# Moving the activation tiles to 256 bytes off the weight rings, and reordering three products of a weight tile

### Which function is being tuned?

```python
proj = rms_norm(h, pre_norm_g[l]) @ w_in[l]          # layer 1
y = mix @ w_out[l]
h = h + rms_norm(y, post_norm_g[l])
...
z = rms_norm_2(x, norm_g) @ w_in                      # layers 2 and 3
q = (rms_norm_2(cq, q_norm_g) @ w_q_up)               # layer 2
kv = (rms_norm_2(ckv, kv_norm_g) @ w_kv_up)
...
return x + (o * jax.nn.silu(gate)) @ w_out
```

### What does the change do?

The filler behind C now brings what follows to the same place modulo 512 as RES, instead of to a multiple of 128. And in three of the four helpers the second and the third product of a tile change places: wh·xh, wl·xh, wh·xl.

```diff
--- before.py
+++ after.py
@@ -59,6 +59,7 @@
 NPROJ = 62
 ARENA = 17088
 LINE = 128
+PAGE = 512
 SCRATCH = 1024
 EXTRA = 7
 
@@ -184,7 +185,7 @@
         self.XHT, self.XLT = ([x[:, c, :] for c in range(KT)] for x in (self.XH, self.XL))
         at.append(aligned(nc))
         self.C = self.sb("C", [P, nconst])
-        self.fill_line("PAD_C")
+        self.fill_line("PAD_C", PAGE, at[0])
         self.CR = nc.alloc_sbuf_tensor_at("CR", [P, 3, T], F32R, offset=at[3] + 4 * cc["bones"][0])
         self.PRM = self.sb("PRM", [P, 2 * P])
         at.append(aligned(nc))
@@ -225,9 +226,9 @@
         x = self.AR[:, 24 * T:30 * T].rearrange("p (n t) -> p n t", t=T)
         return x[:, 0:TB, :], x[:, TB, :], x[:, TB + 1, :]
 
-    def fill_line(self, name):
-
-        gap = -((self.nc.sbuf_base + 31) // 32 * 32) % LINE
+    def fill_line(self, name, unit=LINE, like=0):
+
+        gap = (like - (self.nc.sbuf_base + 31) // 32 * 32) % unit
         if gap:
             self.sb(name, [P, gap // 4])
 
@@ -559,8 +560,8 @@
         for c in range(nk) if part is None else range(nk // parts * part, nk // parts * (part + 1)):
             wh, wl = high[:, c, :], low[:, c, :]
             mm(out, wh, xh[k0 + c], start=(start and c == 0), stop=False)
-            mm(out, wh, xl[k0 + c], start=False, stop=False)
-            last = mm(out, wl, xh[k0 + c], start=False, stop=(stop and c == nk - 1))
+            mm(out, wl, xh[k0 + c], start=False, stop=False)
+            last = mm(out, wh, xl[k0 + c], start=False, stop=(stop and c == nk - 1))
         if part in (None, parts - 1):
             last.then_inc(self.s_used, 1)
 
@@ -575,8 +576,8 @@
                     pe.wait_ge(self.s_low, n + 1)
                 wh, wl = self.shaped(self.high, n)[:, c, :], self.shaped(self.low, n)[:, c, :]
                 mm(bank[:, :], wh, xh[k0 + c], start=(start and c == 0), stop=False)
-                mm(bank[:, :], wh, xl[k0 + c], start=False, stop=False)
-                last = mm(bank[:, :], wl, xh[k0 + c], start=False, stop=(stop and c == nk - 1))
+                mm(bank[:, :], wl, xh[k0 + c], start=False, stop=False)
+                last = mm(bank[:, :], wh, xl[k0 + c], start=False, stop=(stop and c == nk - 1))
                 if c == nk - 1:
                     last.then_inc(self.s_used, 1)
 
@@ -589,8 +590,8 @@
         for c in range(nk):
             wh, wl = high[:, c, at:at + P], low[:, c, at:at + P]
             mm(out, wh, xh[k0 + c], start=(c == 0), stop=False)
-            mm(out, wh, xl[k0 + c], start=False, stop=False)
-            last = mm(out, wl, xh[k0 + c], start=False, stop=(c == nk - 1))
+            mm(out, wl, xh[k0 + c], start=False, stop=False)
+            last = mm(out, wh, xl[k0 + c], start=False, stop=(c == nk - 1))
         return last
 
     def tokens(self, pe, n, bank, blocks, xh, xl, k0, start=True, stop=True):
```

### Where does the old version spend its time?

One profiled execution on the slowest core, in us unless ns is written; L12 is line 12 of the kernel. 1 busy time (PEld: TensorE's weight loads), 2 busy tenths in 40 slices (PEclk: granted clock), 3 DMA queues, 4 the chain that ended last, 5 costly groups with the idle time before them and its releaser, 6 DMA issues. The chain is left out here.

```text
span 3156.6 us, 51865 instructions
## 1 busy us (share of the span) xinstructions
PE 3120.8 (99%) x21457; PEld 2548.4 (81%) x21457; DVE 1762.2 (56%) x3081; ACT 1274.1 (40%) x2328; POOL 192.9 (6%) x154
## 2 busy tenths in 40 slices
PE   8999999999999999999999999999999999999999
PEld 6877777777778778788888888888888888888787
DVE  4335555555666744644457776335556656665822
ACT  4124343433444422523346665323334434443421
POOL 0000000001011101000001010110000000000000
PEclk9999999999999999999999999999999999999999
DMA  8423333332232353343331113433223223332452
GB/s 254 120 80 91 90 87 97 98 115 58 68 97 70 113 168 102 107 111 101 107 104 54 54 58 121 150 114 111 83 85 102 90 78 100 94 94 76 165 158 83
DMA packets 494640, 324.25 MB, mean 103 GB/s; under 512 B 27195, under 2 KB 449694, under 8 KB 494407
## 3 DMA queue, kind: packets, MB, share of 16 engines
q1 hardware_dynamic: 494374, 320.94, 34.2%
q10 hardware_dynamic: 32, 0.01, 0.0%
HBM read 276.05 MB, written 44.85 MB: 102 GB/s over the span
## 5 line engine op out<-in xcount | busy, mean ns | idle before, releaser
L561 PE MATMUL PS<-XH,WHT 128*128 128x512 f32 (+1 forms) x2224 | 896.8, 403 | 4.3 <-issue 1.7
L549 DVE TENSOR_TENSOR WLT<-AR,WHT 128x1024 fp32r<-128x1024 f32 (+1 forms) x430 | 526.7, 1231 | 662.8 <-ACT WHT L543 662.4
L563 PE MATMUL PS<-XH,WLT 128*128 128x512 f32 (+1 forms) x2224 | 875.8, 394 | 0.0
L543 ACT ACTIVATE WHT<-AR 128x1024 fp32r<-128x1024 f32 (+1 forms) x430 | 447.4, 1043 | 605.0 <-PE PS L563 477.2
L562 PE MATMUL PS<-XL,WHT 128*128 128x512 f32 (+1 forms) x1712 | 675.2, 394 | 0.0
L561 PEld LDWEIGHTS PS<-XH,WHT 128*128 128x128 f32 (+1 forms) x2224 | 417.3, 188 | 105.7 <-issue 9.3
L563 PEld LDWEIGHTS PS<-XH,WLT 128*128 128x128 f32 (+1 forms) x2224 | 416.7, 187 | 99.3
L562 PE MATMUL PS<-ARR,WHT 128*128 128x512 f32 x1024 | 397.6, 388 | 0.0
L562 PEld LDWEIGHTS PS<-XL,WHT 128*128 128x128 f32 (+1 forms) x1712 | 321.4, 188 | 74.5 <-issue 4.3
L562 PEld LDWEIGHTS PS<-ARR,WHT 128*128 128x128 f32 x1024 | 192.3, 188 | 41.2 <-issue 0.2
L561 PE MATMUL PS<-XL,WHT 128*128 128x512 f32 x512 | 201.6, 394 | 0.3 <-issue 0.3
(11 more groups left out here) (512 smaller groups left out, 5186.2 us busy)
## 6 DMA issues: line engine op xcount, KB each, us to landing
AR<-b_w_in SPq DMA_DIRECT2D x128, 512.0 KB, 3.9
AR<-w_in SPq DMA_DIRECT2D x122, 512.0 KB, 3.8
AR<-a_w_in SPq DMA_DIRECT2D x48, 512.0 KB, 4.4
AR<-w_out SPq DMA_DIRECT2D x32, 512.0 KB, 4.2
AR<-a_w_out SPq DMA_DIRECT2D x32, 512.0 KB, 3.9
AR<-b_w_out SPq DMA_DIRECT2D x32, 512.0 KB, 4.0
proj_scratch<-AR SPq DMA_DIRECT2D x33, 256.0 KB, 2.0
residual_scratch<-RES SPq DMA_DIRECT2D x8, 1024.0 KB, 6.4
```

What stands on the lines that cost most here:

```text
L543: self.nc.scalar.activation(self.shaped(self.high, n), self.shaped(self.raw, n), ACT.Copy).then_inc(self.s_high, 1)
L549: self.nc.vector.tensor_tensor(self.shaped(self.low, n), self.shaped(self.raw, n), f32(self.shaped(self.high, n)), ALU.subtract).then_inc( ...
L561: mm(out, wh, xh[k0 + c], start=(start and c == 0), stop=False)
L563: last = mm(out, wl, xh[k0 + c], start=False, stop=(stop and c == nk - 1))
```

### How long did it take before?

| what | before |
|---|---|
| median of three runs | 3156.47 us (3155.53 to 3157.28) |
| the profiled execution, its own time | 3158.37 us |
| its span, first to last instruction | 3156.6 us |
| TensorE busy | 3120.8 us, 99% |
| VectorE, ScalarE, GpSimd busy | 56%, 40%, 6% |
| mean granted TensorE clock | 0.999 |

### What did the forecast say?

TensorE, busy 99% of the span, was taken to bound the kernel. Gains of 33.4 and 5.5 us, less 2.4 and 1.5, took 35.0 off the profiled 3158.37 us; with 1.9 down to the median, 3122 us, range 3106 to 3158.

### Did it help?

Faster: a run takes 0.89% less time than it did.

The changed kernel takes 3128.02 us (median; 3127.14 to 3131.32) beside 3156.88 us for the kernel before on the same chip: a ratio of 0.9911, with a 95% interval of 0.9894 to 0.9928, so 28.9 us less. The profiled execution of after took 3128.86 us, its span 3127.1 us.

A forecast was written before the change was run, and what follows sets the result against it.

The forecast's parts named there:

- TensorE's step as the only lever: Whole kernel: TensorE is busy 99% of the span, so time moves hardly unless its step gets shorter.
- The reading rule: The three products of a weight tile: the step is the mean time of one product less 162 ns.
- The padding, 227 ns for a settled stream: 512-column products, all at distance 256: step 227 ns, from 232.4 in layers 1 and 2, 228.8 in layer 3.
- first rival: Three products at distance 256: the stream does not settle, steps of 230 ns, 3145 us; chance 0.20.
- Layer 3, 5.5 us: Layer 3's 3,072 products: steps fall from 228.8 to 227 ns, saving 5.5 us.
- Layers 1 and 2, 33.4 us less 2.4 and 1.5, so 29.5: 6,192 products gain 33.4 us; less 2.4 for idle time (632 to 1106 us), 1.5 for settling, 8 ns a run.
- The order, 0: Exchanging second and third product in the helpers: worth 0, with 6 us kept for the range.
- fourth rival: Neighbouring products sharing weights do cost: order adds 6 us, steps of 226 another 9, 3107 us; chance 0.08.
- Other pairs, 0: L605 to L607, L915, L935, other operand pairs whose distance moves: 0, with 4 us either way as a bound.
- The sum: Whole kernel: 35.0 us less than the profiled 3158.37 us, so 3123.4, as a median 3122 us; chance 0.50.
- second rival: Three products: nothing changes, offset does not matter as SBUF read ports are independent; 3156 us, chance 0.10.
- third rival: Three products: steps settle on a longer 233.2 ns throughout, losing 18.5 us, 3175 us; chance 0.12.

The follow-up runs named there:

- run 3: The changed kernel with the filler 256 bytes longer, so XH, XL and RESR stand at distance 0 from the weight rings: 3130.26 us, ratio 0.9915.
- run 2: The kernel before with only the new product order, its filler unchanged (distance 128): 3158.40 us beside 3157.78, ratio 1.0003.
- run 4: The changed kernel with the filler 384 bytes longer, so XH, XL and RESR stand 384 from the weight rings: 3157.48 us, ratio 0.9999.
- run 1: The changed kernel with the products back in the old order, so the padding alone against the kernel before: 3129.23 us, ratio 0.9909.
- run 8: The changed kernel, filler 256 bytes longer and a 128-byte pad between rings (high ring at distance 0, low at 384): 3156.12 us, ratio 0.9992.
- run 12: The layout of run 8, with the six products of two neighbouring tiles ordered high, high, low, low, high, high: 3166.32 us beside 3155.93.
- 32, 96, 192 and 224: Distances in bytes of XH, XL and RESR from the rings; changed kernel, filler 224, 160, 64, 32 bytes longer: 3169.86, 3176.19, 3178.72, 3174.60 us.
- run 5: The changed kernel with the filler 64 bytes longer, so XH, XL and RESR stand 192 from the weight rings: 3178.72 us, ratio 1.0065.

### Why was the prediction right?

**TensorE's step as the only lever**: right. Nothing waits that didn't, and the time follows the step.

**The reading rule** (step = mean of one − 162): right at the settled level, a median of 389 and a step of 226.7. Lines of after, min/median/max:

```profile
L564 PE MATMUL PS<-XL,WHT x1712: 387/389/628, 47.1 to 2102.0; 128*128 128x512 f32 x189, 128*24 128x512 f32 x2
...
L564 PE MATMUL PS<-ARR,WHT x1024: 387/389/398, 2108.1 to 3121.4; 128*128 128x512 f32 x171
```

**The padding, 227 ns for a settled stream**: right, 226.7. The four products around L3691 were the row to trust. L2759's 393, which gave the first rival its 230, was the weaker analogue, but not because of its neighbours at distance 0: that is a good distance (run 3), and the line (L2760 in after) has not moved:

```profile
L2760 PE MATMUL PS<-EXTR x64: 387/393/398, 1598.5 to 1928.7; 128*128 128x512 f32 x64
```

It stands in sets of six products, and by the starts in after a set right behind a settled product keeps steps of 226 and 227 ns (at 1598.25 us), while one behind a product of 256 columns has 228 to 236 (at 1619.46 us). So its 393 mixes settled sets with beginnings. The first rival, a stream that doesn't settle, holds for beginnings only.

**Layer 3, 5.5 us**: right; 2,440 × 1.99 ns and 578 × 1.28 ns (stage table) are 5.6 us.

**Layers 1 and 2, 33.4 us less 2.4 and 1.5, so 29.5**: the steps gave 27.0 (the six rows of the stage table). Three terms differ. Only 5,914 of the 6,192 products are followed by another start within 260 ns, −1.5. The settled step is 0.3 ns shorter than taken, +1.8. And settling was mis-sized: the excess over 226.7 ns, summed over the six rows, is 2,000 × 1.5 + 787 × 2.5 + 588 × 0.3 + 1,288 × 0.6 + 511 × 1.95 + 740 × 0.05 = 7.0 us, with 1.1 more in layer 3, where I had 1.5 for all. The price of 8 ns a run came from L3691's maximum, the first products of one run; a beginning lasts up to 11 steps, and there are about 300 ends of runs in these stages, not 190. Against that, the 2.4 us taken off for waits from 632 to 1106 us come back in this count, which holds steps alone (787 × 3.15 ns = 2.5 us in that stage). With 29.5 − 1.5 + 1.8 − 5.5 + 2.4 the terms come to 26.7, against the 27.0 measured. Whether waits ate a part of it stays open. The stage got 4.1 us shorter between the two profiled executions (474.5 to 470.4), but runs 2 and 4, with the steps of before, take 472.1 and 472.7 there, and run 1 and run 3 both 471.1: only 1.0 to 1.6 us.

**The order, 0**: right, by run 2 (1.0003) and run 1 (0.9909). The fourth rival, that sharing costs, falls with it.

**Other pairs, 0**: nearly. L915 and L935 stand at 594 and 597, against 595 and 597. L606 (L605 before) is 3 ns longer over XH, outside the 2 ns named, and unchanged over RESR. From start to start the products of L605 to L607 (lines of before) between 2140 and 3010 us take 185.5 us, where before took 183.0: 2.4 us more, inside the 4 us kept as a bound. Runs 1 and 3 have 185.5 as well, runs 2 and 4 have 183.1, so it is the layout's doing: what shortens the products of 512 columns lengthens these of 256. Run 8, with the low ring elsewhere, has 283 over XH and 290 over RESR; why isn't shown. TensorE's time in that stage outside the products of 512 columns of the three helpers rose from 305.3 to 307.0 us. L3691, which was to stay as it was, went from a median of 391 to 389.

**The sum**: 35.0 forecast, 29.5 between the two profiled executions (3158.37 − 3128.86). The steps gave 27.0 + 5.6 = 32.6, and settling is the largest part of what is missing there. The other 3.1 us were lost outside the steps: 1.7 in layer 3, as just said; the rest isn't traced here, but the fallen clock of the last section has a part in it (the stage from 1106 to 1264 us got 2.1 us shorter, where its steps give 3.1).

**The second rival**, no change because the two reads are independent, is refuted by run 1: no instruction, wait or neighbour differs from before, and the step does. The Trainium skill (TensorE: Matmul & The Clock Gate, Step-by-step: what each phase is for) says that loading the next weights takes nothing from the running product. Here the same loads and products take 226.7, 232.4 or 234.2 ns with their offsets alone, so the measurement speaks against reads that never touch each other; that it is the next load that slows a product isn't shown, since runs 8 and 12 leave open which read matters. **The third rival**, a slower steady pattern of 233.2, exists, but not at 256: it is what 32, 96, 192 and 224 hold in layers 1 and 2. Its price of 3175 is what these runs cost (3169.86 to 3178.72).

### What carries over to other kernels?

Where TensorE is bound by back-to-back products, compute the start-to-start step in an uninterrupted stretch and compare it between operands; if one operand has a shorter step than the others with the same shape, look at where the tiles lie before looking at the schedule. In this kernel streaming tiles and weight tiles at the same place modulo 256 gave 226.7 ns in the long stretch, against 232.4 to 234.2 elsewhere, for the price of a filler. That is a finding about products of 512 columns in float32r: those of 256 columns got longer. Take off something for each beginning of a run: the stage up to 632 us, mostly runs of 24 and 48, kept about three quarters of the gain, (232.45 − 228.20) / (232.45 − 226.7).

### What was not expected of the hardware?

The period is 256 bytes and the good place is narrow: 32 bytes off to either side costs all of it and more (3169.86 and 3174.60 us, above before's 3156.88), as far as these runs go, in which AR, EXT and the rings also leave the multiples of 128 bytes. A step can change at an unchanged distance of its own (ARR 388 to 398, run 5); whether by its neighbours isn't shown.

TensorE's granted clock fell briefly at a few places in after. One lies in the window that begins at 1114 us, after 4 us in which TensorE was busy for 2.80:

```profile
1110.00:1114.00 4.00, 2.80 (x22) 1.78 (x22) 2.96 (x9) 0.63 (x1) 0.00 (x0) 1.00 0.00 0
1114.00:1118.30 4.30, 4.24 (x37) 3.17 (x37) 0.51 (x1) 0.66 (x2) 0.00 (x0) 0.68 0.66 181
```

0.68 is a mix of the upper and the lower of its two levels (2.4 and 1.2 GHz); two of L564's four products of 628 ns, the maximum in its row, begin there, and the other two near 1069 us, in a window (1064 to 1074 us) with a granted clock of 0.83. Run 3, with the same steps, has no fall at these places, and its stage from 1106 to 1264 us is 1.6 us shorter. Run 2, in before's layout, has one too (0.72 from 1122 to 1128 us), so it isn't the padding's doing.
